# A fused two-layer transformer block on one core: fourth output block sooner, second stick-breaking group reordered, last product in halves

**Trace summary.** How to read it: one execution, slowest core, us unless ns; L and a number is a source line. 1 busy time by engine, 2 the same in 40 slices (tenths; PEclk the granted TensorE clock), 3 DMA queues, 4 the chain that set the end, 5 groups by cost and what they waited for, 6 DMA issues and landing times.

```text
span 1571.7 us, 20555 instructions
## 1 busy us (share of the span) xinstructions
PE 1557.9 (99%) x7578; PEld 1279.2 (81%) x7578; DVE 1033.1 (66%) x1342; ACT 725.2 (46%) x1086; POOL 682.2 (43%) x668
## 2 busy tenths in 40 slices
PE   9999999999999999999999999999999999999999
PEld 7888787788778998788888888887887888888887
DVE  7424554674688977558484857878777557575848
ACT  6323433325245565345353535476765453444433
POOL 0002110104345453286675748353333484857564
PEclk9999999999999999999999999999999999999999
DMA  7232222232221221422323131222121314141421
GB/s 247 81 107 80 80 80 80 96 107 80 85 76 55 70 79 57 159 81 103 112 80 135 56 134 53 81 81 81 54 81 45 144 54 161 54 161 54 137 78 54
DMA packets 25731, 145.07 MB, mean 92 GB/s; under 512 B 3936, under 2 KB 5680, under 8 KB 9264
## 3 DMA queue, kind: packets, MB, share of 16 engines
q1 hardware_dynamic: 25648, 143.95, 26.5%
HBM read 141.84 MB, written 2.10 MB: 92 GB/s over the span
## 4 chain that ended last, share of the span: by engine, by line
PE 83%; DVE 11%; ACT 3%; issue 1%; POOL 1%; DVEq 0%; ACTq 0%; POOLq 0%
PE ps_G L614 19%; PE ps_G L616 18%; PE ps_G L615 18%; PE ps_C L1274 5%; PE ps_C L1276 5%; PE ps_C L1275 5%; DVE wide L2666 1%; DVE top L2662 1%; PE ps_AV L1103 1%; PE ps_AV L1274 1%; PE ps_AV L1276 1%; PE ps_AV L1275 1%; DVE wide L2858 1%; PE ps_C L713 1%; DVE tmp L2295 1%
## 5 line engine op out<-in xcount | busy, mean ns | idle before, releaser
L614 PE MATMUL ps_G<-ch,wh 128*128 128x512 f32 x800 | 318.7, 398 | 0.7 <-DVE cl L2326 0.5
L616 PE MATMUL ps_G<-ch,wl 128*128 128x512 f32 x800 | 311.7, 390 | 0.0
L615 PE MATMUL ps_G<-cl,wh 128*128 128x512 f32 x800 | 311.6, 389 | 0.0
L614 PE MATMUL ps_G<-nh,wh 128*128 128x512 f32 x504 | 199.8, 396 | 0.4 <-DVE h L2534 0.2
L2990 DVE TENSOR_TENSOR wl<-raw,wh 128x1024 fp32r<-128x1024 f32 (+1 forms) x104 | 179.2, 1741 | 30.7 <-ACT wh L1923 25.1
L616 PE MATMUL ps_G<-nh,wl 128*128 128x512 f32 x504 | 196.4, 390 | 0.0
L615 PE MATMUL ps_G<-nl,wh 128*128 128x512 f32 x504 | 196.2, 389 | 0.0
L614 PEld LDWEIGHTS ps_G<-ch,wh 128*128 128x128 f32 x800 | 150.2, 188 | 39.4 <-issue 7.1
L615 PEld LDWEIGHTS ps_G<-cl,wh 128*128 128x128 f32 x800 | 150.3, 188 | 33.0 <-issue 2.9
L616 PEld LDWEIGHTS ps_G<-ch,wl 128*128 128x128 f32 x800 | 150.2, 188 | 31.6
L2261 DVE TENSOR_TENSOR wl<-raw,wh 128x2048 fp32r<-128x2048 f32 x45 | 105.1, 2336 | 61.6 <-ACT wh L1416 58.5
(11 more groups left out here) (442 smaller groups left out, 3188.6 us busy)
## 6 DMA issues: line engine op xcount, KB each, us to landing
raw<-wst SPq DMA_DIRECT2D x96, 1024.0 KB, 4.9
raw<-quart_d SPq DMA_DIRECT2D x16, 1024.0 KB, 4.9
tabs<-quart_d SPq DMA_DIRECT2D x8, 1024.0 KB, 6.9
mixed_buffers<-quart_d SPq DMA_DIRECT2D x8, 1024.0 KB, 4.9
raw<-wst SPq DMA_DIRECT2D x8, 256.0 KB, 6.3
out<-wide SPq DMA_DIRECT2D x8, 256.0 KB, 2.0
h<-xT SPq DMA_DIRECT2D x7, 256.0 KB, 6.7
raw<-wst SPq DMA_DIRECT2D x2, 512.0 KB, 5.4
```

Source lines behind the costliest of these rows:

```text
L614: mm(o, ah, bh, start=first, stop=False)
L615: mm(o, ah, bl, start=False, stop=False)
L616: return mm(o, al, bh, start=False, stop=last)
```

**Old kernel.**

| | us |
|---|---|
| median of 3 runs | 1573.76 |
| range of these runs | 1573.63 to 1574.47 |
| the profiled execution | 1573.52 |
| its span, first to last instruction | 1571.7 |

**Reference program.**

```
def stick_breaking(q, k, v):            # 8 heads of width 128
    z = einsum('bthd,bshd->bhts', qb, k) * d_h ** -0.5
    lo = where(mask, log_sigmoid(-z), 0.0)
    rc = cumsum(lo, axis=3, reverse=True)
    a = where(mask, exp(log_sigmoid(z) + (rc - lo)), 0.0)
    return einsum('bhts,bshd->bthd', a, v)

def mixer_c(n, w_in, gq, gk, w_out):
    q, k, v = split(n @ w_in)           # q and k then normed head by head
    return stick_breaking(q, k, v) @ w_out

h = h + mixer_c(rmsnorm(h), ...)
h = h + square(relu(rmsnorm(h) @ w_up)) @ w_down
```

**Modification.** Four edits, none of which changes the arithmetic:

1. In the last group, block 3 is treated as block 2 was: its chunks 0 to 5 are done early, in bank C1 (booked as `("fourth",)`), and head 19's result goes to bank ST instead of C1. The order on PE is written anew: all of chunks 0 to 5 of block 1 ahead of head 18's turns, chunks 0 to 3 of blocks 2 and 3 between the two heads' turns, chunks 4 and 5 of both among the last chunks of blocks 0 and 1.
2. In group 1 (heads 12 and 13 attended), ACT and DVE do head 13's weights in halves and in another order, and copy its turned weights out ahead of a root; one `head_stat` comes two chunks later. In the first group, chunk 2 of two blocks goes behind four transposes, and the norm's sum behind chunk 6.
3. Three DVE remainders of a whole weight tile in these two groups are four operations each (`split_pieces`), and half a tile's in group 0 is two, the second of which waits for POOL (`sq_low`).
4. The last product's second bank is done in two halves of 256 columns, the second in bank SX, with an add and a store for each; bank C1's right half is added earlier.

```
-                for hd in (prev, prev + 1):
-                    book(("C0", "C1")[hd - prev], ("av", hd))
+                book("C0", ("av", prev))
+                book("C1" if prev == 10 else "ST", ("av", prev + 1))
...
         book("C2", ("third",))
+        book("C1", ("fourth",))
...
+                    if name == "stick":
+                        project_some(so_, 1, oh, ol, standing, True, False)
+                        do_turns(0)
+                        pe.wait_ge(third_lo, 1)
+                        for key in (("third",), ("fourth",)):
+                            take(key)
+                            part_block(so_, key, range(KC // 2))
+                        do_turns(1)
+                        do_av(0, prev)
+                        do_av(1, prev + 1)
+                        need_tile(so_, 1)
+                        part_block(so_, ("third",), (4, 5))
+                        both(c, False)
+                        part_block(so_, ("fourth",), (4, 5))
+                        both(c + 1, True)
+                        return
...
-                    block_(2, 1, 0, stat_at(1, ("qk", qk0)))
+                    block_(2, 1, 0, stat_at(3, ("qk", qk0)))
...
-                    if name == "outc" and k == 2:
+                    if name == "outc" and k in (2, 3):
+                        key = (("third",), ("fourth",))[k - 2]
                         take_block(st, k)
-                        third(st, range(KC // 2, KC)).then_inc(done[use[("third",)][0]], 1)
+                        part_block(st, key, (6, 7)).then_inc(done[use[key][0]], 1)
...
+                    for y, bank in LAST_HALVES:
                         for c in range(4):
-                            ins = chunk_(c, b)
+                            ins = chunk_(c, 1, y, bank)
                         ins.then_inc(half_done, 1)
...
+                if g == 1:
+                    softplus(prev + 1, HALVES[0])
+                    evac_qk(2, 2)
+                    softplus(prev + 1, HALVES[1])
+                    rsqrt(("qk", qk0 + 1))
+                    exponential(prev + 1, HALVES[0])
+                    evac_qk(3, 3)
+                    split(st, 2)
+                    exponential(prev + 1, HALVES[1])
+                    values_out(wide[:, 3, :], st, 4, 0)
+                    turn(prev + 1)
+                    rsqrt(("qk", qk0 + 2))
...
+            def split_pieces(st, k):
+
+                s = st.slot(k + 1)
+                dve.wait_ge(w_hi, st.tile(k + 1) + 1)
+                for c in range(0, KC, 2):
+                    ins = tt(wl[s][:, c:c + 2, :], raw[s][:, c:c + 2, :], wh[s][:, c:c + 2, :].bitcast(F), ALU.subtract)
+                ins.then_inc(w_lo, 1)
...
+                    tt(wl[s][:, 4:6, :], raw[s][:, 4:6, :], wh[s][:, 4:6, :].bitcast(F), ALU.subtract)
+                    dve.wait_ge(sq_low, 1)
+                    tt(wl[s][:, 6:8, :], raw[s][:, 6:8, :], wh[s][:, 6:8, :].bitcast(F), ALU.subtract).then_inc(w_lo, 1)
...
+                    def tile_and_first_half():
+                        split_pieces(st, 1)
+                        weights(prev + 1, part=0)
...
+                        for n, (y, bank) in enumerate(LAST_HALVES):
+                            dve.wait_ge(half_done, pt.half(6, 1) + n)
+                            to = accumulator(1, 1)[:, y]
+                            tt(to, to, ps[bank or X[1]][:, y], ALU.add).then_inc(acc_added, 1)
```

More of the change, by code:

```diff
@@ L583, in _ @@
                     store(b, n)
[L584 to L587, removed]
+            for n, (b, y) in enumerate(((0, slice(0, S)), (1, slice(0, TW)), (1, slice(TW, S)))):
+                sp.wait_ge(acc_added, end.added(6) - 1 + n)
+                sp.dma_start(out[b * P:(b + 1) * P, S + y.start:S + y.stop], accumulator(b, 1)[:, y]).then_inc(stored, 16)
+            sp.wait_ge(stored, 16 * (KC + 1))
         @block.tensor
@@ L1038, in _, with part_block @@
                             last.then_inc(done[use[key][0]], 1)
[L1041 to L1043 removed]
+            def part_block(st, key, chunks):
+                s, o = st.slot(1), bank_of(key)
+                col = slice(0, P) if key == ("third",) else slice(P, 2 * P)
                 for c in chunks:
[L1045 removed]
+                    ins = three(o[:], wh[s][:, c, col], wl[s][:, c, col], oh[:, c, :], ol[:, c, :], c == 0, c == KC - 1)
                 return ins
@@ L1138, in attention_group, with both @@
                         do_scores(1)
-                    early = 4 if name == "dsa" else 2
-                    project_some(so_, 1, oh, ol, standing[:early], True, False)
-                    do_turns(0)
[L1142 to L1146, removed]
+                    c = OUT_CHUNK(prev)
+                    def both(c, last):
+                        mixed(c)
+                        for k in range(2):
+                            project_some(so_, k, oh, ol, [c], False, last)
+                    if name == "stick":
[14 more added lines that the diff above has]
+                        return
+                    project_some(so_, 1, oh, ol, standing[:4], True, False)
+                    do_turns(0)
+                    project_some(so_, 1, oh, ol, standing[4:], False, False)
                     do_turns(1)
@@ L1380, in first_stick_blocks @@
                 take_block(st, 1)
-                some((0, 1), range(3))
+                some((0, 1), range(2))
                 pe.wait_ge(acc_added, end.added(6))
@@ L2528, in part @@
                             hk = chunk(h, i * 4 + k)
-                            if name == "outc" and k == 2 and not whole:
-                                ready(dve, ("third",))
-                                moved_use(tt(hk, hk, bank_of(("third",))[:], ALU.add), ("third",))
+                            if name == "outc" and t and not whole:
+                                key = (("third",), ("fourth",))[c]
+                                ready(dve, key)
+                                moved_use(tt(hk, hk, bank_of(key)[:], ALU.add), key)
                                 dve.sem_inc(moved[f"G{st.bank(k)}"], 1)
@@ L3064, in layer @@
                     half_of(6, 0)
+                    if f and pt.last:
+                        dve.wait_ge(half_done, pt.half(4, 1))
+                        to, (y, _) = accumulator(1, 1), LAST_HALVES[1]
+                        tt(to[:, y], to[:, y], ps[X[1]][:, y], ALU.add)
                     add_up(4, X, 1, 1)
```

59 lines of the change are left out of this document (29 added, 30 removed).

**Forecast.** PE was taken as the bound, busy 1557.9 of 1571.7 us. Terms -1.5 + 5.4 - 0.2 - 0.9 - 0.2 = +2.6 on 1573.52 gave 1576.1, stated as 1576.3, range 1573.6 to 1580.0.

**Outcome.** Run time stayed within half a per cent, up by 0.33%.

The changed kernel takes 1579.21 us in the median of 7 runs (1578.07 to 1579.72); the kernel before, beside it, 1573.76 (7 runs, 1573.58 to 1574.47). The ratio is 1.0033 with a 95% interval of 1.0023 to 1.0042: 5.4 us slower. The prediction was 1576.3 with a range up to 1580.0. The profiled execution of the changed kernel is the fastest of the seven, 1578.07, 4.55 over the profiled one of before.

What follows compares the result with a forecast made beforehand.

Steps and rivals of the forecast that it cites:

- the clock's rival: Behind block 4's new wait, PE's clock falls to half rate: 2.4 us more, 1578.7 in all; chance 0.30.
- the chain's term: Last group: 24 matmuls moved ahead of block 1's end uncover ACT's and DVE's 8.98 us chain to block 4; loss of 5.4.
- edit 1's two terms: Last group's new order: a gain of 1.5 at heads 18 and 19's turns and a loss of 5.4 before block 4.
- Blocks 2 and 3 behind block 1: Last group: block 4 starts 5.4 us later, with waits of about 0.9 at block 3 and 4.8 at block 4.
- The turns of heads 18 and 19: Last group: exponential waits go (-2.4), a C2 wait comes (+1.2), small waits between chunks go (-0.3); gain of 1.5.
- my sum of 2.6: Whole kernel: all predicted gains and losses added, without a clock fall, 2.6 us slower than before.
- The argument that the wait may be too short to lower the clock: At block 4: the point held against the clock's rival, that PE's 4 to 5 us idle may be just too short.
- Groups 0 and 1: Reordered work and split tiles in the first two groups: gains of 0.2 in group 0 and 0.9 in group 1.
- head 13's turns: Group 1: PE still waits about 1.5 for DVE's chain, since reordering the halves takes nothing off DVE's list.
- at nothing: Split tiles, groups 0 and 1: extra starts under 0.1 us per tile, POOL getting in between adds no work; priced zero.
- The rival on DVE's chains: POOL slipping between tile pieces delays head 12's or 13's weights; PE waits another 1.2 in their turns, 1577.5; chance 0.12.
- The end: Last product in halves: +0.16 for short matmuls, -0.21 to -0.27 for the add, -0.1 for the store; gain of 0.2.

Runs made afterwards that it cites:

- E3: Changed kernel with chunks 4 and 5 of blocks 2 and 3 moved behind block 1's end, 24 matmuls before block 4 instead of 12; 1575.71 us.
- E4: Changed kernel plus 16 matmuls with unread results between block 3 and block 4; 1576.45 us.
- E5: Changed kernel, PE's order kept; behind block 1, ACT and DVE make the new tile and add block 2 ahead of their other work; 1573.80 us.
- E2: Changed kernel with the last group's new PE order and bank use taken back, everything else kept; 1572.52 us.
- E11: Changed kernel plus 8 useless matmuls in the wait ahead of block 4; 1577.68 us.
- E1: Kernel before with only the last group's new PE order and bank use; 1579.90 us.
- E8: Kernel before with only the last product's second bank done in two halves; 1573.61 us.
- E9: E6 with the remainder of the tile of blocks 2 and 3 in group 1 made by one DVE operation instead of four; 1569.70 us.
- E12: E10 with the last two tiles of groups 0 and 1 made by one DVE operation each, so no pieces are left; 1568.90 us.
- E6: Changed kernel with E5's ACT and DVE order, E3's cover, and chunks 4 and 5 of block 1 behind head 18's turns again; 1570.25 us.
- E10: E9 with the second half of group 0's tile remainder made by one operation that doesn't wait for POOL; 1569.12 us.

**Why the prediction was right in its range and low in its number.**

The measured 1579.2 lies in the range up to 1580.0 only because of the clock's rival, to which the range had been stretched; the forecast's own range ended at 1577.3. And that the kernel lost 5.4 us, as much as the chain's term, is chance: 3.9 of edit 1's two terms, less what edits 2 to 4 gain, and some 3 of clock.

**Blocks 2 and 3 behind block 1: +5.4, right.** The chain took 8.99 where 8.98 were read in the earlier trace rows, the wait was foreseen at 4.8 and is 4.55, that at block 3 at 0.9 and is 0.56 (0.72 with the 0.16 that each wait holds PE up beyond its listed length; the prediction's own two times, 1208.5 and 1209.27, gave 0.77). E3 (more cover, same chain), E4 (same chain, filled) and E5 (same cover, shorter chain) each moved the wait as a chain beside a cover must.

**The turns of heads 18 and 19: -1.5, right.** Both waits for the exponential went and the one for C2 came, 1.11 for 1.2:

```profile
1193.17 0.47 PE L617 MATMUL ps_C<-nh,wh 128*128 128x512 f32 x1 [1.11 <-ACT mixed_buffers L1509]
```

With the clock held up (E4) and edits 2 to 4 taken off (E2), edit 1 costs 1576.45 - 1572.52 = 3.9 us, which is -1.5 + 5.4. The profiled runs say the same: from head 14's scores to block 4 it took 128.63 us before (1086.92 to 1215.55) and 132.53 after (1085.82 to 1218.35).

**The clock: the step that failed.** The forecast gave a chance of 0.42 to a kernel that keeps its clock through the new wait, and 0.30 to the rival, priced at 2.4 us. The rival came. E4 takes the clock's part out and leaves the start of block 4 where it was: 2.3 over the kernel before of its set, against my sum of 2.6. So the sum over waits was nearly right and the clock was missing in it, at 5.4 - 2.3 = 3.1 us, where the rival's case had 2.4 of bounds of 1.8 to 3.6. The 8 to 16 slow matmuls in that price stood on no row: in the profiled runs 8 starts were 0.4 apart in the changed kernel, 8 in E11 and 11 in E1. The profiled run of the changed kernel lost 1.7, the other six up to 1.8 more; where those lost it, no trace shows. The argument that the wait may be too short to lower the clock was the wrong half to back: in the changed kernel 7 of 7 runs have a mean clock under 1.000, behind a wait of 4.55.

**Groups 0 and 1: undersized, and the places wrong.** Edits 2 and 3 were put at -1.1. The traces say -1.5: group 0, from the first matmul on `small,wide` to head 12's scores, took 45.08 us before (992.40 to 1037.48) and 44.81 after, which is -0.3 for -0.2; group 1, from there to head 14's scores, 49.44 and 48.22, which is -1.2 for -0.9. E2 less E8 is -1.1 by the medians and -1.4 by the spans. But head 13's turns, where a wait of 1.5 was forecast to stay, have none, and a wait of 1.3 stands at block 2 instead, in a place where the pieces of the tile were put "at nothing". DVE and POOL there, in the changed kernel and then in E9:

```profile
1049.39 0.69 DVE L2907 TENSOR_TENSOR mixed_buffers<-ps_C,wide 128x512 f32<-128x512 f32 x1
1050.12 3.64 DVE L2303 TENSOR_TENSOR wl<-raw,wh 128x512 fp32r<-128x512 f32 x4
1050.39 1.61 POOL L2267 TENSOR_TENSOR nl<-sq,nh 128x512 fp32r<-128x512 f32 x1
...
1053.81 0.50 PE L617 MATMUL ps_G<-ch,wh 128*128 128x512 f32 x1 [1.31 <-DVE wl L2303]
```

```profile
1050.80 2.35 DVE L2297 TENSOR_TENSOR wl<-raw,wh 128x2048 fp32r<-128x2048 f32 x1
1051.07 3.21 POOL L2268 TENSOR_TENSOR nl<-sq,nh 128x512 fp32r<-128x512 f32 x1
```

Whole, the tile takes DVE 2.35 and POOL's remainder 3.21, of which all but about 1.1 lies under DVE's operation. In four pieces the tile takes 3.64, because POOL's operation comes in while the second piece waits, and POOL is through 1.6 us sooner. I had written that POOL's slipping in "moves work about but adds none"; that is true of the two engines together, but PE waited for the one that was put back. The rival on DVE's chains had the mechanism at the wrong engine operation, a head's weights instead of the tile. In group 0 the -0.3 is the balance of a gain and a loss: with edit 3 undone (E12) the group takes 44.44.

Head 13's turns were said to wait because another order of the halves takes nothing off DVE's list. The traces show that it does. Head 13's last exponential ends 39.45 us behind the start of head 12's scores before, 38.67 in the changed kernel and 38.50 in E9. In the kernel before, two operations of a root on DVE stood ahead of head 13's weights and ran beside POOL's square and remainder (1062.67 to 1067.36); in the new order they stand between the halves, with POOL idle from 1067.78 to 1073.37, and take 1.4 us instead of 2.7. Before, then now:

```profile
1065.14 1.07 DVE L2295 SCALAR_TENSOR_TENSOR tmp<-tmp 128x512 f32<-128x512 f32 x1 [0.38 <-ACT tmp L1449]
1066.24 1.67 DVE L2296 SCALAR_TENSOR_TENSOR tmp<-tmp 128x512 f32<-128x512 f32 x1
```

```profile
1070.39 0.69 DVE L2338 SCALAR_TENSOR_TENSOR tmp<-tmp 128x512 f32<-128x512 f32 x1
1071.12 0.69 DVE L2339 SCALAR_TENSOR_TENSOR tmp<-tmp 128x512 f32<-128x512 f32 x1
```

This is read from the traces; no run has the order alone.

**The end: -0.2, undersized.** It is -0.4 by the traces and -0.5 by E8, whose interval takes in no change. Behind the last matmul's start 0.59 us less: the add starts 0.11 sooner, takes 0.42 for 0.69, and the store and the rest behind it 2.17 for 2.38. The last of these I had at 0.1, and the first not at all.

```profile
1572.89 0.28 PE L1297 MATMUL ps_SX<-wh,nl 128*128 128x256 f32 x1
1573.21 0.42 DVE L3128 TENSOR_TENSOR wide<-wide,ps_SX 128x256 f32<-128x256 f32 x1 [1.02 <-PE ps_SX L1297]
```

**What to carry to other kernels.**

Before matmuls are moved ahead to fill small waits, look for the chain on other engines that they cover where they stand, and compare the two lengths: here 36 matmuls (8.2 us) covered a chain of 8.98, and 24 of them were spent on waits of 2.1. If they are wanted ahead, shorten the chain first: putting ACT's and DVE's work on the next tile ahead of work that nobody waits for took 3.3 us off it, and the same idea of the change (E6, with edits 2 to 4, which gain 1.6 alone) then gained 3.9 instead of losing 5.4. A wait of PE can cost more than its length: the 4.55 us here brought 3.1 more by the clock. And an operation of DVE in pieces lets POOL in between them: here that made PE wait 1.3 us, and all the pieces together lost 1.2.

**What the runs showed of the hardware.**

**The same kernel's clock falls in some runs and not in others.** With 0.9 us of wait ahead of block 4 (E4) no run of 11 had a mean clock under 1.000, with 2.1 (E5) 4 of 11, with 2.7 (E3) 7 of 11, with 2.8 (E11) 4 of 8, with 4.55 (the changed kernel) 7 of 7 and with 4.6 (E1) 5 of 5. But of the kernel before, without any wait over 1.1 us there, 8 of the 82 runs beside the experiments had it too, some 1.8 us longer than the rest, and so had 8 of the 60 runs of E2, E6 to E10 and E12. The 4 of E5 are too few to set it apart from these. Behind the wait at block 4 a trace shows the fall in the changed kernel, in E1 and in E11; for E3 and E5 none does. The profiled runs of E1, E6 and E10 show where it falls otherwise, all three in the same stretch of the first block, behind a row of 64x64 matmuls and with PE busy throughout. E6's:

```profile
480.00:482.00 2.00, 2.00 (x21) 1.17 (x18) 1.93 (x7) 1.02 (x3) 2.00 (x4) 1.00 0.00 0
482.00:484.00 2.00, 2.00 (x6) 1.57 (x7) 1.68 (x6) 1.87 (x3) 2.00 (x4) 0.60 0.00 0
484.00:486.00 2.00, 2.00 (x4) 0.91 (x4) 0.00 (x0) 0.00 (x0) 1.39 (x3) 0.55 0.00 0
486.00:488.00 2.00, 2.00 (x11) 1.60 (x10) 1.83 (x4) 1.11 (x2) 0.00 (x0) 1.00 0.71 180
```

In all of these traces the clock came back to 1.00 by itself under steady matmuls. In the median, runs with a mean clock of 0.999 took 1.3 to 2.1 us more than the others of their kernel, and E11's slowest, at 0.997, took 4.9; it is not profiled, and E1's profiled run at 0.997 has two falls. The moment varies too: 0.4 us behind the start of block 4 in the changed kernel, 0.8 in E11, and 1.9 us ahead of it in E1. The Trainium skill ("TensorE: Matmul & The Clock Gate", Part 1: The HAM clock gate) has it that an idle PE is at half rate, and of a kernel's start that the number of slow matmuls differs from run to run with the phase. Half rate agrees with the 0.50 here; E3 and E11 differ from run to run as well, and what decides it no run here shows.

**POOL and DVE take turns by whole operations.** In E9 all but 1.13 of the 3.21 us of POOL's remainder lie under DVE's 2.35; the next one, with DVE not at work, takes 1.29 (at 1058.25). The Trainium skill ("SBUF — State Buffer", SBUF: two separate sides) calls the port pair they share a lock held for a whole instruction. The two fences on block 2 of group 1 agree, and they show the other side of it: once DVE's operation is cut in four, POOL's comes in behind the first piece.
